# Expert token rows and expert outputs kept on chip: gathers and scatters as matrix products, eleven raw buffers

## The diff under test

The two tables in device memory, their zeroing, the spreading, the reads, the stores and the fetches are gone, and with them all of GpSimd's arithmetic on row numbers. The normed token rows stay in `tok`; TensorE gathers the tokens of units 1 to 7 from there by products with one-hot matrices that VectorE builds, and turns these matrices for the way back. Outputs of a wide unit are split into a high and a low part and scattered by products into PSUM, from where VectorE adds them with their gates to `acc`; outputs of a small unit are scattered by float32 products. This work for a pair of units (wide and small) is put into the chunks 1 to 6 of a small unit's loop: the products of the wide unit ahead of it, of the small unit before, the gathers of the next two units, and the turning. For the first pair it lies in the first wide unit. VectorE lists positions and gates by unit. The space that is freed gives two more raw buffers, eleven in place of nine, with new orders in which pieces take them; the first unit has an order of its own.

```diff
-RAW_SLOTS, SPLIT_SLOTS = 9, 3
+RAW_SLOTS, SPLIT_SLOTS = 11, 3
...
-WIDE_PLACES = places((range(9), range(8), range(9), range(8), range(8)))
-FEW_PLACES = places((range(RAW_SLOTS + LENT), range(9), range(9), range(9)))
+ROUND = range(RAW_SLOTS)
+WIDE_PLACES = places(((8, 9, 10, *range(8)), ROUND, range(10), range(10)))
+FIRST_PLACES = places((ROUND, ROUND, range(10), range(10)))
+FEW_PLACES = places(((10, *range(10), *range(RAW_SLOTS, RAW_SLOTS + LENT)), range(9), range(8), range(8)))
...
+            if 9 <= s < RAW_SLOTS:
+                return flat[:, 0:PIECE] if s == 9 else sq3[:]
...
-            pool.wait_ge(w_used, 4)
-            for u in range(1, STORED + 1):
-                pool.dma_start(token_slots[u * P:(u + 1) * P, :], c_zero).then_inc(zero_rows, 16)
-            pool.dma_start(output_slots[STORED * P:(STORED + 1) * P, :], c_zero).then_inc(zero_rows, 16)
-            for u in SMALL_UNITS[:-1]:
-                pool.dma_start(output_slots[u * P + SMALL:(u + 1) * P, :], c_zero[0:P - SMALL, :]).then_inc(zero_rows, 16)
...
-            pool.wait_ge(zero_rows, 16 * (STORED + FEW))
-            pool.wait_ge(rows_scaled, 2 * QT)
-            for t in range(QT):
-                for choice in range(2):
-                    pool.indirect_dma_start(token_slots, token_row(2 * t + choice), flat[:, t * D:(t + 1) * D],
-                                            None).then_inc(spread_in, 16)
-            pool.wait_ge(spread_in, 64)
-            pool.nop().then_inc(y_free, 1)
-            for u in range(1, STORED + 1):
-
-                if u >= 2:
-                    pool.wait_ge(slots_turned, 2 * (u - 1))
-                held = SMALL if u in SMALL_UNITS else P
-                for i in range(P // SQUARE):
-                    rows = token_slots[u * P:u * P + held, i * QUAD:(i + 1) * QUAD].rearrange("(g b) d -> b g d", b=SQUARE)
-                    got = slot_rows[i * SQUARE:(i + 1) * SQUARE, 0:held // SQUARE * QUAD]
-                    pool.dma_start(got.rearrange("b (g d) -> b g d", d=QUAD), rows).then_inc(slots_in, 16)
-
-                pool.wait_ge(y_ev, 2 * u + 2)
-                if u - 1 in SMALL_UNITS:
-                    for h in range(2):
-                        rows = output_slots[(u - 1) * P:(u - 1) * P + SMALL, h * BANK:(h + 1) * BANK]
-                        pool.dma_start(rows, bm["y"][h * SMALL:(h + 1) * SMALL, 0:BANK]).then_inc(y_stored, 16)
-                else:
-                    pool.dma_start(output_slots[(u - 1) * P:u * P, :], bm["y"][:]).then_inc(y_stored, 16)
-                pool.wait_ge(y_stored, 16 * (u + sum(1 for n in SMALL_UNITS if n < u)))
-                pool.nop().then_inc(y_free, 1 if u < STORED else 1 + MAX_UNITS)
-
-
-            pool.wait_ge(acc_ev, 4)
-            for t in range(QT):
-                for choice in range(2):
-                    pool.indirect_dma_start(outputs_of[t][:, choice * D:(choice + 1) * D], None, output_slots,
-                                            token_row(4 + 2 * t + choice)).then_inc(fetched, 16)
...
+            def few_tokens(f):
+
+                act.wait_ge(few_gathered, f + 1)
                 act.copy(bm["few"][:], ps[:, 5, :]).then_inc(few_ready, 1)
...
+            def turned_picks(f):
+
+                act.wait_ge(pick_turned, f + 1)
+                act.copy(bm["payT"][:, 0:SEQ], ps[:, 7, 0:SEQ])
+                s = slice((1 + f % 2) * SEQ, (2 + f % 2) * SEQ)
+                act.copy(bm["payT"][:, s], ps[:, 7, SEQ:2 * SEQ]).then_inc(pick_kept, 1)
...
+                    if u < LAST and i in (4, 5):
+                        gathered_high(f + 2, (i - 4,))
+                    if u < LAST and i == 6:
+                        few_tokens(f + 1)
+                        turned_picks(f + 1)
+
+            def output_out(a):
+
+                act.wait_ge(w_used, (a + 1) * PIECES + C_MOE)
                 for h in range(2):
...
+            def pick_pair(u):
+
+                for t in range(QT):
+                    for h in range(2):
+                        ins = dve.tensor_scalar(bm["pick_few"][:, t, h * SMALL:(h + 1) * SMALL], slots[:, 0:SMALL],
+                                                bm["pos_of"][:, t, u + 1:u + 2], None, ALU.is_equal)
+                for t in range(QT):
+                    ins = dve.tensor_scalar(bm["pick"][:, t, :], slots, bm["pos_of"][:, t, u:u + 1], None, ALU.is_equal)
+                ins.then_inc(pick_of, 1)
...
+            dve.nop().then_inc(y_low, E)
+
+            def add(done, t, half, bank, gate_at):
+
+                dve.wait_ge(sc_done, done)
+                a = bm["acc"][:, t, half * BANK:(half + 1) * BANK]
+                dve.scalar_tensor_tensor(out=a, in0=ps[:, bank, :], scalar=bm["gate_of"][:, t, gate_at], in1=a,
+                                         op0=ALU.mult, op1=ALU.add).then_inc(acc_done, 1)
+
+            def add_wide(f, half):
                 for t in range(QT):
+                    add(8 * f - (4 if f else 0) + 2 * half + t + 1, t, half, (3, 7)[t], slice(2 * f, 2 * f + 1))
+
+            def add_few(f, t):
+
+                for half in range(2):
+                    add(8 * f + 8 + 2 * t + half + 1, t, half, (3, 7)[half], slice(2 * f + 1, 2 * f + 2))
+
+            def last_outputs(u):
+
+                dve.wait_ge(y_ev, u * 2 + 1)
...
+                for n, done in enumerate((1, 3, 2, 4)):
+                    add(u * 4 + done, n // 2, n % 2, SUMS[2 * (n % 2) + n // 2], bass.ds(u, 1))
+
+            def wide_out(a):
+
                 for h in range(2):
+                    s = slice(h * BANK, (h + 1) * BANK)
+                    dve.wait_ge(wide_high, 2 * a + h + 1)
+                    dve.tensor_tensor(bm["gl"][:, s], ps[:, 2 + h, :], raw_f(bm["gh"][:, s]), ALU.subtract).then_inc(wide_low, 1)
...
+                    if first and j == 9:
+                        dve.wait_ge(gathered, 2)
+                        pick_pair(0)
...
+            def gather_few(f):
+
+                pe.wait_ge(pick_of, f + 1)
+                pe.wait_ge(tok_scaled, 2 * QT)
+                if f:
+                    pe.wait_ge(gl_ready, 2 * f + 1)
+                for k in range(KD):
+                    for t in range(QT):
+                        ins = pe.matmul(ps[:, 5, k * SMALL:(k + 1) * SMALL], bm["tok"][:, t, k * P:(k + 1) * P],
+                                        bm["pick_few"][:, t, 0:SMALL], start=(t == 0), stop=(t == QT - 1), skip_group_check=True)
+                ins.then_inc(few_gathered, 1)
+
+            def turn_picks(f):
+
+                if f:
+                    pe.wait_ge(acc_done, 8 * f - 4)
+                for n, name in enumerate(("pick", "pick_few")):
+                    for t in range(QT):
+                        ins = pe.transpose(ps[:, 7, n * SEQ + t * P:n * SEQ + (t + 1) * P], bm[name][:, t, :], ident)
+                ins.then_inc(pick_turned, 1)
+
+            def scatter_wide(f, half):
+
+                before_ = 8 * f - (4 if f else 0)
+                if half == 0:
+                    pe.wait_ge(pick_kept, f + 1)
+                    pe.wait_ge(wide_low, 2 * f + 2)
+                s = slice(half * BANK, (half + 1) * BANK)
+                for t in range(QT):
+                    if half:
+                        pe.wait_ge(acc_done, before_ + t + 1)
+                    to = bm["payT"][:, t * P:(t + 1) * P]
+                    pe.matmul(ps[:, (3, 7)[t], :], to, bm["gh"][:, s], start=True, stop=False)
+                    pe.matmul(ps[:, (3, 7)[t], :], to, bm["gl"][:, s], start=False, stop=True).then_inc(sc_done, 1)
+
+            def scatter_few(f, t, banks, before_):
+
+                pe.wait_ge(few_y, f + 1)
+                for half in range(2):
+                    if before_:
+                        pe.wait_ge(acc_done, before_ + half + 1)
+                    s = slice(half * SMALL, (half + 1) * SMALL)
+                    to = raw_f(bm["payT"][s, (1 + f % 2) * SEQ + t * P:(1 + f % 2) * SEQ + (t + 1) * P])
+                    pe.matmul(ps[:, banks[half], :], to, bm["y"][s, 0:BANK], start=True, stop=True).then_inc(sc_done, 1)
+
+            pe.nop().then_inc(payT_done, E)
+            pe.nop().then_inc(half_done, E)
             def unit_body(u, a, scatter, first=False):
...
+                    before_ = 8 * f - (4 if f else 0)
+                    if i in (1, 2):
+                        scatter_wide(f, i - 1)
+                    if f and i in (3, 4):
+                        scatter_few(f - 1, i - 3, (3, 7), before_ + 2 + 2 * (i - 3))
+                    if u < LAST and i in (3, 4):
+                        if i == 3:
+                            pe.wait_ge(pick_of, f + 2)
+                        gather(i - 3)
+                    if u < LAST and i == 5:
+                        gather_few(f + 1)
+                    if u < LAST and i == 6:
```

More of the change, by code:

```diff
@@ L115 @@
 SORTED = E - 1
-LAST = MAX_UNITS
+LAST = E - 1
 SUMS = (4, 7, 5, 6)
@@ L191, in constants @@
```

(143 more changed lines are left out.)

204 lines of the change are left out of this document (60 added, 144 removed).

## The program it belongs to

```python
def _moe(h, w_router, w_gate, w_up, w_down):          # 8 experts, 1024 -> 3584 -> 1024, float32
    x = h.reshape(b * l, d)
    logits = (x @ w_router).astype(jnp.float32)
    top_v, top_i = lax.top_k(logits, TOP_K)            # TOP_K = 2
    gates = jax.nn.softmax(top_v, axis=-1)
    combine = jnp.sum(jax.nn.one_hot(top_i, N_EXPERTS) * gates[..., None], axis=1)
    out = jnp.zeros_like(x)
    for e in range(N_EXPERTS):
        out = out + combine[:, e:e + 1] * _swiglu(x, w_gate[e], w_up[e], w_down[e])
```

## Where the time went without the edit

| | |
|---|---|
| time, median of the runs | 1370.21 us |
| the profiled execution: its own time | 1369.32 us |
| its span in the trace | 1367.5 us |
| TensorE busy | 1282.7 us (94%) |
| VectorE busy | 779.9 us (57%) |
| ScalarE busy | 640.7 us (47%) |
| GpSimd busy | 63.0 us (5%) |
| weight queue (q1), packets' time as a share of 16 engines | 77.6% of the span, 422.67 MB |
| GpSimd's queue (q0) | 3.2% of the span, 16.23 MB |
| chain of work that ended last | TensorE 63%, DMA 21%, VectorE 8% |

### Its profile

The page is one execution under the profiler, slowest core; times in us unless marked ns, Lnnn a source line. Parts: engine busy times, 40 slices in busy tenths (PEclk is TensorE's granted clock), DMA queues, the critical chain, the costliest instruction groups (busy, mean ns, idle before and its releaser), DMA issues.

```text
span 1367.5 us, 18297 instructions
## 1 busy us (share of the span) xinstructions
PE 1282.7 (94%) x7360; PEld 962.3 (70%) x7360; DVE 779.9 (57%) x920; ACT 640.7 (47%) x669; POOL 63.0 (5%) x92
## 2 busy tenths in 40 slices
PE   9999999999999999998799998889999889999885
PEld 8999999999999877862257883237885236787221
DVE  6555766553988499940159870128883116986112
ACT  6554644443566687730047760027772006774001
POOL 0100000000000025000000000000000000000100
PEclk9999999999999999999999999999999999999998
DMA  7464454553443679999999999999999999999995
GB/s 298 185 234 159 151 183 136 178 196 129 151 155 124 257 278 368 411 412 393 422 405 421 422 395 384 422 421 410 420 416 381 418 421 407 422 420 400 422 422 228
DMA packets 75802, 440.16 MB, mean 322 GB/s; under 512 B 7296, under 2 KB 9344, under 8 KB 30608
## 3 DMA queue, kind: packets, MB, share of 16 engines
q1 hardware_dynamic: 71680, 422.67, 77.6%
q0 software_dynamic: 3888, 16.23, 3.2%
q10 hardware_dynamic: 144, 0.02, 0.0%
HBM read 432.86 MB, written 11.01 MB: 325 GB/s over the span
## 4 chain that ended last, share of the span: by engine, by line
PE 63%; DMA 21%; DVE 8%; issue 4%; ACT 3%; SPq 0%; DVEq 0%; ACTq 0%
DMA raw<-in_moe_w_gate 9%; PE ps L2429 7%; PE ps L2304 6%; PE ps L2305 6%; PE ps L2310 6%; DMA unsplit<-in_moe_w_down 5%; PE ps L1809 5%; DMA unsplit<-in_moe_w_gate 4%; PE ps L1799 4%; PE ps L1800 4%; PE ps L2328 3%; PE ps L2329 3%; PE ps L2336 3%; PE ps L1847 2%; PE ps L1864 2%
## 5 line engine op out<-in xcount | busy, mean ns | idle before, releaser
L1474 DVE TENSOR_TENSOR wl<-raw,wh 128x2048 fp32r<-128x2048 f32 x120 | 274.1, 2289 | 51.1 <-ACT wh L928 50.5
L928 ACT CAST wh<-raw 128x2048 fp32r<-128x2048 f32 x120 | 229.6, 1914 | 101.4 <-PE ps L2305 37.4
L2304 PE MATMUL ps<-wh,gh 128*128 128x512 f32 x448 | 177.8, 397 | 8.1 <-ACT wh L928 7.4
L2305 PE MATMUL ps<-wh,gl 128*128 128x512 f32 x448 | 177.0, 395 | 0.0
L2429 PE MATMUL ps<-raw,few 128*64 128x512 f32 x288 | 137.5, 628 | 38.3 <-issue 33.1
L992 ACT ACTIVATE sil<-ps 64x512 f32<-64x512 f32 x28 | 16.5, 588 | 325.2 <-PE ps L2431 325.2
L2431 PE MATMUL ps<-raw,few 128*64 128x512 f32 x288 | 138.1, 630 | 0.0
L2429 PEld LDWEIGHTS ps<-raw,few 128*64 128x64 f32 x288 | 39.0, 143 | 121.1 <-issue 121.1
L1686 DVE COPY few_act<-ps 128x256 f32<-128x256 f32 x28 | 11.9, 425 | 194.9 <-PE ps L2443 194.9
L2310 PE MATMUL ps<-wl,gh 128*128 128x512 f32 x448 | 121.0, 392 | 0.2 <-DVE wl L1474 0.2
L1138 DVE TENSOR_TENSOR wl<-raw,wh 128x4096 fp32r<-128x4096 f32 (+1 forms) x18 | 73.2, 4069 | 61.9 <-ACT wh L687 39.7
(11 more groups left out here) (350 smaller groups left out, 2550.0 us busy)
## 6 DMA issues: line engine op xcount, KB each, us to landing
raw<-in_moe_w_gate SPq DMA_DIRECT2D x84, 1024.0 KB, 15.5
raw<-in_moe_w_up SPq DMA_DIRECT2D x76, 1024.0 KB, 14.8
raw<-in_moe_w_down SPq DMA_DIRECT2D x56, 1024.0 KB, 15.9
unsplit<-in_moe_w_down SPq DMA_DIRECT2D x36, 1024.0 KB, 16.5
unsplit<-in_moe_w_up SPq DMA_DIRECT2D x32, 1024.0 KB, 15.8
raw_more<-in_moe_w_down SPq DMA_DIRECT2D x20, 1024.0 KB, 15.7
unsplit<-in_moe_w_gate SPq DMA_DIRECT2D x16, 1024.0 KB, 18.2
raw<-in_diff_w_qkv SPq DMA_DIRECT2D x8, 1536.0 KB, 6.3
```

The lines of the kernel that those rows point to most:

```text
L928: act.copy(split_piece(wh, p), raw_piece(p)).then_inc(wh_ready, 1)
L1474: dve.tensor_tensor(split_piece(wl, p), raw_piece(p), raw_f(split_piece(wh, p)), ALU.subtract).then_inc(wl_ready, 1)
L2304: pe.matmul(ps[:, bank, :], gh[:, s], w, start=(k0 + k == 0), stop=False)
L2305: ins = pe.matmul(ps[:, bank, :], gl[:, s], w, start=False, stop=False)
```

## A guess before measuring

The prediction took weight transfers (DMA) to bound the kernel from about 535 to near 1345 us. Sum: 1370 - 31 (GpSimd's transfers) - 4 (buffers) + 6 (loss from added TensorE work) = 1341 us, range 1324 to 1361.

## Timing with the edit

Change in run time: -3.0%.

The changed kernel takes 1328.1 us (median) against 1369.9 us before: ratio 0.970, 95% interval 0.969 to 0.971, 41.8 us less. The ratio rests on the fast runs alone; one of the four launches of the kernel before took 2779 us.

The account below looks back on a forecast made before the run.

Parts of the forecast that it names:

- The weight transfers bound the expert stage from about 535 us on: From about 535 us until the last piece lands, near 1345 us, weight transfers bound the kernel, at DMA share 1.01.
- 26 to 36 us go with the other transfers: Taking GpSimd's transfers off the DMA engines saves 26 us for their share, up to 36 us with mixing.
- The 26 us: Time of GpSimd's queue on the DMA engines from 500 us on: 9.70 MB in 3.0% of 868 us.
- mixing: Possible extra cost of GpSimd's transfers running among the weight transfers, taking the saving from 26 to as much as 36 us.
- its mean of 400 GB/s: Mean rate set against 421 to 422 GB/s in stretches without GpSimd's queue, as ground for a mixing cost.
- Two more buffers save at most 5 us: Two more buffers hold 2.1 MB loaded ahead of the stage, since DMA share was 0.82 between 500 and 535 us.
- The added products on TensorE fit into its waits: Gathers, turns and scatters, estimated at 10 us a pair, just fit the small unit's spare time, near 20 us.
- a quarter of the gain is lost: Perhaps lost where TensorE now waits on VectorE and ScalarE; entered in the sum as 6 us.
- the bound of 18 us: Upper limit for a pair's added TensorE work: some 80 records at 0.22 us each.
- The pair of units keeps the pace of DMA: A wide and a small unit together advance at DMA's pace; TensorE's spare time lies in the small units.
- The prediction's rival: TensorE stands in small units for one-hot matrices and PSUM adds; pairs 7 us longer, end near 1385 us; slower 0.05.

## Afterwards

### Why the prediction was right in its main term and short by 13 us

The prediction gave 1341 us (1324 to 1361); the change took the kernel from 1369.9 to 1328.1 us. **The main cause is the DMA time that GpSimd's transfers of token rows and outputs had taken from the weights.** With these transfers alone left out of the kernel before (units 1 to 7 then multiply stale rows), it took 1339.8 us: 29 of the 42 us.

- *The weight transfers bound the expert stage from about 535 us on, and 26 to 36 us go with the other transfers.* The amount was right, 29 us; what it is made of was not, and two errors offset each other. The 26 us were the share of GpSimd's packets from 500 us on (9.70 MB in 3.0% of 868 us). But up to 600 us they cost nothing: TensorE was full at the end of the first wide unit (30.00 of 30 us from 570 to 600 us), and the first small unit started at 601.1 us with the transfers and at 601.4 us without them. From 600 to 1345 us they were 7.34 MB in 2.7% of the time, 20 us. The other 10 us are what the prediction called mixing: the weight queue's packets, 299 MB either way, took 731 us of the DMA engines' time beside them and 720 us without. The prediction's own ground for mixing was a misreading: its mean of 400 GB/s takes in the start and the end of the stage, and from 600 to 1345 us the mean was 412.
- *Two more buffers save at most 5 us, by what is loaded ahead of the stage.* Right in kind, too small in size: 9 us. With nine buffers in the orders of before, the changed kernel took 1337.3 us. From 480 to 600 us, in the first wide unit, it loaded at 335 GB/s and with eleven buffers at 362: 3.2 MB more, 8 us at 421 GB/s, where the prediction had counted 2.1 MB. After that both forms moved 421 GB/s (600 to 1240 us). The lead is spent at the end, where TensorE takes 83.5 us for the last small unit with eleven buffers and 89.3 us with nine. Whether the number of buffers or their order gives the lead was not separated.
- *The added products on TensorE fit into its waits, but a quarter of the gain is lost: 6 us.* For a full pair of units 10 us were estimated and 14 us measured, still under the bound of 18 us, and the loss was not there. Without GpSimd's transfers, with the pads, nine buffers and none of these products the kernel took 1337.6 us (0.976 of before, 0.973 to 0.979); with the products and nine buffers 1337.3 us (0.976, 0.975 to 0.978). So they cost nothing that these runs can show, to some 4 us. They replaced waits: between 480 us and the end TensorE waited 45 us without them and 11 us with them. Only the gathers in the first wide unit, where TensorE had almost no gaps, show a price (the first small unit starts at 605.3 in place of 599.4 us), and the later pairs make most of it good. In the changed kernel TensorE waited 3.9 us in all for other engines and transfers after 480 us.
- *The pair of units keeps the pace of DMA, with the added work just fitting in.* This step failed for the kernel behind the change: TensorE had become a bound as well. In its chain of waits TensorE has 84% and DMA 1%, TensorE is busy 713.6 of the 715 us from 600 to 1315 us, and with the gathers of seven units done twice (25 us more of products) the kernel took 1352.0 us, 24 us more. The change used up TensorE's spare time, so a second helping of the same work is paid. DMA is close behind: with weights at 421 to 422 in place of 426 to 427 GB/s the changed kernel is 5 to 7 us slower. The prediction's rival, in which the pairs become TensorE-bound and longer, had half of this: small units start 207 to 209 us apart after the change, and 218 to 219 us before it.
- *A term was missing.* The change also pads the buffers, from 128 bytes behind a multiple of 512 in their partition onto one. The kernel before with nothing but the pads took 1360.1 us, 9 us less, and its stretches of weights ran at 427 in place of 421 GB/s. The changed kernel without them took 1334.9 us, so there they are worth some 5 to 7 us. The Trainium skill, "DMA: Bandwidth & Descriptors", section "How a descriptor splits into AXI transactions", says that a descriptor that does not start on a 256-byte boundary fetches from the boundary below and pays for the unused bytes. For rows of 8192 bytes, shifted by 128, an estimate from that page's beats of 32 bytes is 260 beats for 256, 1.6%. The traces agree in size (421 to 427 GB/s is 1.4%), though here the shifted side is the write into SBUF and the page speaks of reads; no run separates the two sides or finds the boundary that counts.

Step by step the runs lead from one kernel to the other: 1369.0 us before, 1339.8 without GpSimd's transfers, 1337.6 with the pads too, 1337.3 with the added products as well, and 1328.1 with eleven buffers. That is 29, 2, 0 and 9 us, beside the forecast of 31, nothing for the pads, a loss of 6, and 4. The terms depend on the order: the pads gave 9 us alone on the kernel before, 2 us in this order (the intervals of the ratios overlap) and 5 to 7 us with all else changed. In this order the small units did get 427 GB/s, but at the end of a wide unit, 1000 to 1040 us, DMA fell to 389 GB/s, where it had 399 without the pads. That its buffers were full there sooner is likely and not shown.

Two of the prediction's sums do not come out. A quarter of its gain of 35 us would be 9 us and not 6, and four pairs, each longer by 7 us, would end at 1398 us and not near 1385.

### What to carry to other kernels

Where DMA is full, price a side transfer by its share of the engines' time, but only over the stretch in which DMA is the bound, and expect the other packets to slow down beside it (here 20 us and 10 us). Look in the same stage for idle time of another engine that can make the same data: here it was free until that engine was full, and after that 25 us more of products cost 24 us. More buffers can pay by what they load before DMA becomes the bound, so compare the forms there; a dip of the GB/s later on may be made good in the next unit, so compare means over whole units. Read a diff for changes of address too: padding alone sped up the weight transfers.

### What the hardware showed that was not expected

The weight transfers (128 rows of 8 KB) ran at 421 to 422 GB/s into buffers at 128 bytes behind a multiple of 512 and at 426 to 427 GB/s into buffers at a multiple of 512, with the DMA share at 1.01 in both: a busy share of DMA does not show this loss. Small packets on GpSimd's queue cost more than their own time: beside 7.34 MB of them the weight packets took 731 us of the engines' time, and 720 us without them.

The granted clock was 0.96 in stretches of the small units where TensorE had waited for pieces (640 to 680 us before, busy 31.59 of 40 us) and 1.00 in the same stretch of the changed kernel, where it did not wait. The 0.96 is a mean: the clock stood at its upper level, 2.4 GHz, and for a short part at the lower one, 1.2 GHz. Single gate and up products of the small units took up to 1061 ns before and at most 644 ns after; in their largest group the mean fell from 628 to 597 ns. So where the added work filled the waits, the products that were there already ran faster too. What the clock alone is worth here was not tried.
